# One pool for FFN operands and activations, next operands begun beside the last FFN pairs, and mixer work weighted by stage

## The chip, the cores and the metric

The kernel runs on the 8 cores of one Trainium2 chip. Each core works by itself on 2 of the 16 sequences of the batch; the cores exchange nothing. The time is the device time of one execution in microseconds, taken on the slowest core. The profile shows one execution on that core (core 0 here). A core has five engines: TensorE (PE; its weight loads are listed as PEld), VectorE (DVE), ScalarE (ACT), GpSimd (POOL) and SyncE (SP), which here issues most DMAs.

## What is computed

Two layers, each a half-weight FFN, a token mixer with four head groups, and a second half-weight FFN. The input x is (16, 2048, 1024) float32.

```python
def swiglu(h, w1, w3, w2):
    return (jax.nn.silu(h @ w1) * (h @ w3)) @ w2
...
    for l in range(DEPTH):
        h = rms_norm(x, ffn1_norm[l])
        x = x + 0.5 * swiglu(h, ffn1_w1[l], ffn1_w3[l], ffn1_w2[l])
        h = rms_norm(x, mix_norm[l])
        x = x + token_mixing(h, w_in[l], ...)
        h = rms_norm(x, ffn2_norm[l])
        x = x + 0.5 * swiglu(h, ffn2_w1[l], ffn2_w3[l], ffn2_w2[l])
```

D_FF is 2816. The mixer is an input projection; compressed, selected and sliding-window attention (group A), a gated 3-tap convolution (B), sliding-window attention with sinks (C) and multi-scale pooling (D); a norm by group; and an output projection.

## The kernel before

**Half steps.** The FFN work of a core is cut into 16 half steps, numbered 0 to 15 in the order of `steps`. One half step takes 1024 tokens (two blocks of 512) of one sequence through one FFN. Its matrix products are done by a Strassen-like scheme with seven products in place of eight: the operand is split into four quadrants, Q(hk, n) with hk the half of the 1024 features and n the token block, and four sums of quadrants T1 to T4 are made as well. So a half step needs Q11, Q21, Q22 and T1 to T4 as operands; Q12 is only used to make T1 and T3.

**Four stages of a half step.** The 22 chunks of the hidden dimension are worked as 11 pairs, 6 in a first group and 5 in a second. A half step issues 924 matmuls of 128x512 in this order: first stage, up-projections of group 1 (`w13_group(0)`, 336 matmuls); second stage, down-projection of group 1 (`w2_group(0)`, 168); third stage, up-projections of group 2 (`w13_group(1)`, 280); fourth stage, down-projection of group 2 (`w2_group(1)`, 140). The stages with down-projections also read the residual x into XP tiles, add to it on DVE (`upd`, listed as XP<-ps,XP), and write it back. Four of these XP tiles (`kept`) stay from the second stage to the fourth.

**Operands of the next half step.** `prep_ffn` makes them: for each token block a broadcast of 1/rms (`rs`: POOL copies, PE transposes, ACT copies to an FR tile), then per quadrant four loads of x (128x512 float32, 256 KB each) and four DVE instructions scalar_tensor_tensor (x times gain times 1/rms, to float16), and the sums T1 to T4 as DVE instructions of 128x2048. All of it is put into the fourth stage, one part ahead of each of the four blocks of the down-projection (`part(0)` to `part(3)`). Loads for j = 0 and 2 of each quadrant go to tiles of the pool GP, those for j = 1 and 3 to the pool XP.

**Mixer work** of one sequence and layer runs beside FFN half steps that do not depend on it. Its instructions get positions along the axis of half steps (`mixer_pos`), evenly before the change (`warp` gives back its argument with G2R = 1.0).

**Order.** The program is recorded as a graph and then put into a static order by a list scheduler (`Graph.schedule`): each engine takes, of the instructions that its model holds ready, the one with the lowest position; a DMA is held back until TensorE's FFN work has come to its position. Tiles of a pool are handed out strictly in the order in which the program text first uses them, so a tile waits for those ahead of it in its pool. SP and DVE each work their list in order: an instruction that waits holds up all behind it.

**Pools that matter here** (pages of 128 x 1 KB; XP: 2 KB): XO (28 pages) holds seven operand quadrants of 4 pages; GP (42) holds the activations of a group (7 pages a pair once its sums are made) and the x tiles of 2 pages; XP (8) holds residual and x tiles; W (35) the weights; five PSUM banks serve the FFN, three the mixer.

## Time and profile before

| what | value |
|---|---|
| time, median of 3 runs | 4813.41 us (4804.35 to 5226.68) |
| the profiled execution, its own time | 4813.68 us |
| its span on the slowest core (core 0) | 4812.6 us |
| spans of the 8 cores | 4754.4 to 4812.6 us |
| mean granted TensorE clock, core 0 | 0.979 |
| PE busy | 4521.1 us, 94% |
| DVE busy | 3501.8 us, 73% |
| ACT busy | 2359.9 us, 49% |
| POOL busy | 977.9 us, 20% |
| DMA mean rate | 202 GB/s |

The span is the time from the first to the last instruction of a core. Busy time is the union of an engine's instructions. The granted clock is 1.00 at 2.4 GHz and 0.5 at 1.2 GHz; a mean of 0.9 over a stretch is a fifth of it at the lower level.

### The profile page before, as it was taken

Reading aid. Unit: us, or ns where it says so; the run is one execution under the profiler, and the core shown is the slowest. Engines: PE = TensorE matmul, PEld = TensorE weight load, DVE = VectorE, ACT = ScalarE, POOL = GpSimd, SP = SyncE. Lnnn points to the kernel's source line nnn. Section 1 sums busy time; section 2 is a strip of 40 time slices with the busy share of each in tenths; the row PEclk is TensorE's granted clock in tenths of the full one; section 3 lists DMA queues with packets and bytes.
Section 4 is the critical chain, followed back from the end, with each engine's and each line's share of the span. In section 5 each row is a group of like instructions: output and inputs, shape, how many; then the busy total and the mean of one; then the engine's idle time right before and its main releaser. Section 6 shows DMA issues by size and latency. Waiting matters only on the chain.

```text
span 4812.6 us, 92156 instructions; the slowest of 8 cores (4754.4 to 4812.6 us)
## 1 busy us (share of the span) xinstructions
PE 4521.1 (94%) x27484; PEld 2174.6 (45%) x27484; DVE 3501.8 (73%) x7198; ACT 2359.9 (49%) x4597; POOL 977.9 (20%) x1547
## 2 busy tenths in 40 slices
PE   7879999999988999999979999999998999999999
PEld 3334445454444444444434545454444444444434
DVE  7667686867867767777657786767777867777676
ACT  3234556565534554355534555465645544556222
POOL 2112222221223122231122221121122231211000
PEclk9989999999999999999999999999999999999999
DMA  8988657654997558884586656544666887554655
GB/s 187 238 246 229 198 177 242 206 170 145 260 235 207 182 181 250 222 226 167 171 252 195 186 197 207 198 154 160 216 206 201 216 232 236 189 172 157 204 192 188
DMA packets 408758, 974.34 MB, mean 202 GB/s; under 512 B 46256, under 2 KB 46512, under 8 KB 408272
## 3 DMA queue, kind: packets, MB, share of 16 engines
q1 hardware_dynamic: 364592, 883.53, 55.2%
q0 software_dynamic: 43680, 84.92, 12.3%
q8 instruction: 234, 3.83, 0.3%
q14 instruction: 252, 2.06, 0.1%
HBM read 800.40 MB, written 252.76 MB: 219 GB/s over the span
## 4 chain that ended last, share of the span: by engine, by line
PE 78%; DMA 12%; issue 3%; DVE 3%; POOL 1%; ACT 1%; SPq 1%; DVEq 0%; ACTq 0%; POOLq 0%
PE ps L602 77%; DMA XP<-xd 2%; DMA GP<-xd 2%; DMA XM<-xd 1%; DMA xd<-XP 1%; DMA XP<-xT 1%; DMA W<-w2a 1%; DMA W<-w 1%; SPq L647 1%; DVE XP L620 1%; ACT ETP L611 1%; DVE XO L620 1%; DMA W<-s 0%; DVE MX L620 0%; DMA s<-W 0%
## 5 line engine op out<-in xcount | busy, mean ns | idle before, releaser
L602 PE MATMUL ps<-XO,W 128*128 128x512 f16 x9856 | 2317.3, 380 | 43.9 <-ACT ps L610 15.9
L602 PEld LDWEIGHTS ps<-XO,W 128*128 128x128 f16 x9856 | 925.2, 98 | 1074.8 <-issue 98.3
L602 PE MATMUL ps<-GP,W 128*128 128x512 f16 x4928 | 1193.0, 387 | 105.6 <-DVE XP L620 63.1
L611 ACT ACTIVATE ETP<-ps,RQK 128x512 bf16<-128x512 f32 (+1 forms) x1072 | 649.8, 638 | 237.0 <-PE ps L602 228.6
L620 DVE SCALAR_TENSOR_TENSOR XP<-ps,XP 128x512 f32<-128x512 f32 x768 | 519.0, 688 | 338.4 <-PE ps L602 264.6
L602 PEld LDWEIGHTS ps<-GP,W 128*128 128x128 f16 x4928 | 462.9, 99 | 638.4 <-issue 178.9
L611 ACT ACTIVATE FT<-ps 128x512 f16<-128x512 f32 x704 | 419.9, 596 | 596.6 <-PE ps L602 439.3
L602 PE MATMUL ps<-MX,WM 128*128 128x512 f16 x2944 | 695.4, 384 | 17.8 <-DVE MX L620 9.0
L620 DVE SCALAR_TENSOR_TENSOR FT<-FT,ps 128x512 f16<-128x512 f16 x704 | 481.7, 684 | 240.9 <-ACT FT L611 229.9
L618 DVE TENSOR_TENSOR W<-W 128x512 f16<-128x512 f16 (+2 forms) x1200 | 547.3, 465 | 93.0 <-DMA W<-s 38.1
L637 POOL TENSOR_SCALAR_AFFINE_SELECT ETP<-ETP 128x512 bf16<-128x512 bf16 x364 | 253.4, 699 | 1408.2 <-ACT ETP L611 1405.7
L610 ACT COPY ps<-ps 128x512 f32<-128x512 f32 x480 | 275.4, 574 | 450.5 <-PE ps L602 371.5
L602 PEld LDWEIGHTS ps<-MX,WM 128*128 128x128 f16 x2944 | 277.8, 99 | 339.3 <-issue 45.1
L618 DVE TENSOR_TENSOR ps<-ps,S 128x512 f32<-128x512 f32 x352 | 244.9, 696 | 128.2 <-PE ps L602 91.6
L618 DVE TENSOR_TENSOR FT<-ps,S 128x512 f16<-128x512 f32 x352 | 242.0, 688 | 67.9 <-PE ps L602 64.9
L610 ACT COPY S<-ps 128x512 f32<-128x512 f32 x352 | 206.3, 586 | 165.8 <-PE ps L602 163.1
L618 DVE TENSOR_TENSOR GP<-ps,FT 128x512 f16<-128x512 f32 x352 | 241.8, 687 | 60.7 <-PE ps L602 57.4
L618 DVE TENSOR_TENSOR GP<-GP 128x1024 f16<-128x1024 f16 (+1 forms) x448 | 260.4, 599 | 5.9 <-DVE GP L618 0.5
L611 ACT ACTIVATE FQ<-XP 128x512 bf16<-128x512 f32 x240 | 148.4, 628 | 162.0 <-DVE XP L620 104.8
L602 PE MATMUL ps<-QALL,KSLC 128*128 128x512 bf16 x544 | 196.4, 382 | 9.1 <-DVE STT L625 5.6
L618 POOL TENSOR_TENSOR RQK<-RQK,NHALF 128x48 f32<-128x48 f32 x16 | 129.1, 8066 | 271.2 <-DVE RQK L623 271.0
L602 PEld LDWEIGHTS ps<-VS,ETP 128*128 128x128 bf16 x2176 | 131.6, 98 | 97.0 <-issue 10.7
(159 smaller groups left out, 4014.5 us busy)
## 6 DMA issues: line engine op xcount, KB each, us to landing
W<-s SPq DMA_DIRECT2D x264, 640.0 KB, 5.1
XP<-xd SPq DMA_DIRECT2D x480, 256.0 KB, 6.8
xd<-XP SPq DMA_DIRECT2D x384, 256.0 KB, 6.4
XM<-xd SPq DMA_DIRECT2D x256, 256.0 KB, 5.8
s<-W SPq DMA_DIRECT2D x88, 640.0 KB, 7.9
WM<-swin SPq DMA_DIRECT2D x210, 256.0 KB, 5.0
W<-s SPq DMA_DIRECT2D x48, 960.0 KB, 6.7
W<-w POOLq DMA_DIRECT2D x176, 256.0 KB, 9.0
```

What stands on the lines that cost most here:

```text
L602: inst = e.matmul(out, lhsT=lhsT, rhs=rhs, start=st, stop=sp_, skip_group_check=True)
L610: return e.copy(out=a["out"], in_=a["in_"])
L611: return e.activation(func=func, **a)
L618: return e.tensor_tensor(**a)
L620: return e.scalar_tensor_tensor(**a)
L637: return e.affine_select(**a)
L647: return e.dma_start(out=out() if callable(out) else out, in_=in_() if callable(in_) else in_)
```

## The change

XO becomes another name of GP, and GP gets 71 pages (28 + 42 before). All loads for quadrants Q11 and Q12 go to XP; of Q21 and Q22 every second one still goes to GP. The first of the four parts is cut in two, `rs` and Q11, and `rs` and Q12; these two are now called in the third stage, through the list `side`, of which each FFN pair takes two entries: at entries 6 and 7 (the fourth of five pairs), or, where eight statistics of x stand ahead of them in the list (half steps 0, 1 and 2), at entries 8 and 9 (the fifth pair). The three other parts stand ahead of the first three blocks of the fourth stage, so T1 and Q21 stand ahead of the first block, Q22 and T2 ahead of the second, T3 and T4 ahead of the third (before: second, third and fourth). The mixer's positions follow a density by stage: 1.0, 1.0, 1.1 and 0.8. The very first operands are made with positions of their own.

```diff
-G2R = 1.0
+DENS = (1.0, 1.0, 1.1, 0.8)
...
-EARLY = 2
+QE = 6
+T34P = -0.5
...
         W = pool("W", 35, 512, F16)
-        XO = pool("XO", 28, 512, F16)
-        GP = pool("GP", 42, 512, F16)
+        GP = pool("GP", 71, 512, F16)
+        XO = GP
...
-                    if tiles is None and (j % 2 == 0):
+                    if tiles is None and (j % 2 == 0 and hk == 2):
                         xt = GP.tile(2)
...
-                    for x in ((("rs", 1), ("quad", 1, 1), ("rs", 2), ("quad", 1, 2)), (("T1",), ("quad", 2, 1)), (("quad", 2, 2), ("T2",)), (("T34",),))[i]:
+                    for x in ((("rs", 1), ("quad", 1, 1)), (("rs", 2), ("quad", 1, 2)), (("T1",), ("quad", 2, 1)), (("quad", 2, 2), ("T2",)), (("T34",),))[i]:
                         part(*x)
...
-            g1 = w13_group(0, early() if EARLY == 0 else ())
-            w2_group(0, g1, False, early() if EARLY == 1 else [])
-            g2 = w13_group(1, early() if EARLY == 2 else ())
+            g1 = w13_group(0)
+            w2_group(0, g1, False, [])
             nxt, part = prep_next()
-            w2_group(1, g2, True, [lambda j=j: part(j) for j in range(4)] if part is not None else [])
+            side = list(early())
+            if part is not None:
+                side += [lambda: None] * (QE - len(side)) + [lambda: part(0), lambda: part(1)]
+            g2 = w13_group(1, side)
+            w2_group(1, g2, True, [lambda j=j: part(j) for j in range(2, 5)] if part is not None else [])
             return nxt
...
-        G2F = 1.0 - 140.0 / 924
+        cuts = (0.0, 336.0 / 924, 504.0 / 924, 784.0 / 924, 1.0)
+        mass = [d * (b - a) for d, a, b in zip(DENS, cuts, cuts[1:])]
+        mass = [m / sum(mass) for m in mass]
 
         def warp(x):
             k = math.floor(x)
             u = x - k
-            d1 = (1.0 - G2R * (1.0 - G2F)) / G2F
-            return k + (u / d1 if u < d1 * G2F else G2F + (u - d1 * G2F) / G2R)
+            for i, m in enumerate(mass):
+                if u < m or i == 3:
+                    return k + min(1.0, cuts[i] + (cuts[i + 1] - cuts[i]) * u / m)
+                u -= m
...
+        G.pos = -0.6
         for n in (1, 2):
             for f in stats_from_x(0, n - 1, [tiles[(n - 1, kc)] for kc in range(8)]):
                 f()
             part("rs", n)
-            part("quad", 1, n)
-            if n == 2:
-                part("T1")
-            part("quad", 2, n)
+        G.pos = -0.5
+        part("quad", 1, 1)
+        part("quad", 2, 1)
+        G.pos = -0.55
+        part("quad", 1, 2)
+        part("T1")
+        part("quad", 2, 2)
         part("T2")
+        G.pos = T34P
         part("T34")
```

What this does to the static order is shown at half step 14, which has no mixer work in its last two stages, so that the rows are few. In the rows, `GN,FR` marks a quadrant instruction, `XP<-ps,XP` an addition to the residual, `W<-W` a sum of weights, and 128x2048 one of T1 to T4.

VectorE before, the second half of half step 14's fourth stage:

```order
L618 TENSOR_TENSOR XO<-XO 128x2048
L620 SCALAR_TENSOR_TENSOR XO<-XP,GN,FR 128x512
L620 SCALAR_TENSOR_TENSOR XP<-ps,XP 128x512
L620 SCALAR_TENSOR_TENSOR XO<-XP,GN,FR 128x512
L618 TENSOR_TENSOR W<-W 128x640 x2
L618 TENSOR_TENSOR W<-W 128x512 x2
L620 SCALAR_TENSOR_TENSOR XO<-GP,GN,FR 128x512
L620 SCALAR_TENSOR_TENSOR XO<-XP,GN,FR 128x512
L620 SCALAR_TENSOR_TENSOR XO<-GP,GN,FR 128x512 x2
L618 TENSOR_TENSOR W<-W 128x512
L620 SCALAR_TENSOR_TENSOR XO<-GP,GN,FR 128x512
```

VectorE after, the same place (the second half of the fourth stage):

```order
L621 SCALAR_TENSOR_TENSOR XP<-ps,XP 128x512 x4
L619 TENSOR_TENSOR W<-W 128x640 x2
L621 SCALAR_TENSOR_TENSOR GP<-GP,GN,FR 128x512
L619 TENSOR_TENSOR W<-W 128x512
L619 TENSOR_TENSOR GP<-GP 128x2048
L621 SCALAR_TENSOR_TENSOR XP<-ps,XP 128x512 x2
L619 TENSOR_TENSOR GP<-GP 128x2048
L621 SCALAR_TENSOR_TENSOR XP<-ps,XP 128x512
```

One quadrant instruction is left there in place of seven or eight; the others moved ahead, and the additions to the residual stand closer together.

VectorE after, in the third stage, at the fourth pair (`FT<-...`, `ps<-ps,S` and `GP<-...FT` are the pair's own instructions):

```order
L619 TENSOR_TENSOR GP<-FT 128x512
L621 SCALAR_TENSOR_TENSOR GP<-XP,GN,FR 128x512 x4
L619 TENSOR_TENSOR ps<-ps,S 128x512
L621 SCALAR_TENSOR_TENSOR FT<-FT,ps 128x512
L619 TENSOR_TENSOR W<-W 128x512 x2
L619 TENSOR_TENSOR FT<-ps,S 128x512
```

Here stands Q11 as four instructions in a row; Q12 follows in the same way one pair later. Before, no quadrant instruction stood in this stage.

SyncE before, the DMAs from the end of the third stage into the fourth (`yT<-XP` is a write of the result):

```order
L647 DMA W<-s 128x2560 x7
L647 DMA W<-s_1 128x3200 x2
L647 DMA XP<-xd 128x512 x4
L647 DMA W<-s_1 128x3200
L647 DMA yT<-XP 128x512
L647 DMA GP<-xd 128x512 x2
L647 DMA yT<-XP 128x512
```

SyncE after, the same weights and the first write of the result as marks:

```order
L648 DMA W<-s 128x2560 x3
L648 DMA XP<-xd 128x512 x4
L648 DMA W<-s 128x2560 x4
L648 DMA XP<-xd 128x512 x4
L648 DMA W<-s_1 128x3200 x2
L648 DMA XP<-xd 128x512 x2
L648 DMA W<-s_1 128x3200
L648 DMA XP<-xd 128x512 x2
L648 DMA yT<-XP 128x512
```

The first four loads for quadrants now stand behind the third of seven weight loads of the third stage, the next four behind the seventh, and eight more loads than before stand ahead of the fourth stage's first write.

## Rows read from the trace of the kernel before

**Rows 1.** Windows, fourth stages of half steps 0 to 15, then their sum.

```profile
core 0: us, PE busy (x) PEld busy (x) DVE busy (x) ACT busy (x) POOL busy (x), PEclk, DMA share, GB/s
242.20:304.10 61.90, 37.55 (x189) 15.95 (x188) 41.28 (x79) 10.94 (x19) 1.68 (x3) 0.78 0.87 256
562.40:635.10 72.70, 63.19 (x390) 29.57 (x389) 49.17 (x108) 29.19 (x55) 10.83 (x17) 0.93 0.89 269
887.50:939.30 51.80, 45.87 (x287) 21.33 (x286) 42.14 (x78) 22.96 (x45) 11.91 (x13) 0.93 0.83 266
1189.60:1237.70 48.10, 43.39 (x313) 21.07 (x312) 41.80 (x86) 26.37 (x45) 10.14 (x15) 0.96 0.85 233
1510.00:1576.50 66.50, 56.43 (x394) 29.48 (x392) 45.55 (x102) 34.34 (x75) 17.12 (x18) 0.90 0.89 261
1819.70:1876.30 56.60, 47.78 (x300) 23.20 (x299) 44.13 (x91) 22.54 (x45) 11.53 (x17) 0.91 0.85 258
2125.00:2187.50 62.50, 54.14 (x388) 26.65 (x387) 51.55 (x109) 32.84 (x62) 10.29 (x15) 0.97 1.01 302
2426.60:2501.30 74.70, 54.98 (x322) 25.46 (x320) 45.04 (x83) 25.42 (x51) 15.45 (x21) 0.86 0.93 280
2759.60:2810.60 51.00, 45.70 (x297) 21.88 (x296) 42.16 (x81) 22.29 (x40) 10.08 (x13) 1.00 0.81 275
3056.90:3116.80 59.90, 48.21 (x264) 21.38 (x263) 49.06 (x92) 18.50 (x34) 8.80 (x10) 0.86 0.74 244
3359.10:3408.00 48.90, 43.14 (x322) 21.41 (x321) 42.38 (x88) 26.93 (x47) 8.26 (x11) 0.97 0.70 234
3661.80:3723.80 62.00, 50.97 (x353) 26.50 (x351) 45.99 (x107) 30.53 (x77) 19.00 (x36) 0.89 0.85 242
3991.20:4056.80 65.60, 57.67 (x349) 26.57 (x347) 48.92 (x97) 27.05 (x51) 10.49 (x17) 0.92 0.90 269
4304.30:4353.50 49.20, 46.83 (x290) 22.63 (x289) 40.18 (x67) 18.78 (x33) 8.49 (x10) 1.00 0.82 273
4558.00:4603.00 45.00, 32.88 (x147) 13.59 (x145) 35.26 (x57) 4.39 (x8) 0.62 (x1) 0.92 0.79 261
4774.00:4805.90 31.90, 30.96 (x141) 12.97 (x139) 20.28 (x35) 2.80 (x5) 0.00 (x0) 1.00 0.72 245
sum 908.30, PE 759.69 PEld 359.62 DVE 684.89 ACT 355.85 POOL 154.71; mean PE 47.48 PEld 22.48 DVE 42.81 ACT 22.24 POOL 9.67
```

**Rows 2.** Windows, first stage of half step 12; sums of first, second, third stages.

```profile
3723.80:3838.10 114.30, 113.55 (x697) 54.40 (x696) 94.44 (x205) 64.84 (x124) 33.24 (x57) 1.00 0.83 209
...
sum 1587.70, PE 1561.03 PEld 749.54 DVE 1228.42 ACT 885.25 POOL 332.01; mean PE 97.56 PEld 46.85 DVE 76.78 ACT 55.33 POOL 20.75
...
sum 872.20, PE 826.69 PEld 401.33 DVE 531.65 ACT 312.44 POOL 169.54; mean PE 51.67 PEld 25.08 DVE 33.23 ACT 19.53 POOL 10.60
...
sum 1411.50, PE 1368.26 PEld 659.34 DVE 1049.20 ACT 794.97 POOL 304.62; mean PE 85.52 PEld 41.21 DVE 65.58 ACT 49.69 POOL 19.04
```

**Rows 3.** Groups of instructions on DVE: count, busy us, mean ns, idle before, releasers.

```profile
L620 DVE SCALAR_TENSOR_TENSOR XP<-ps,XP 128x512 f32<-128x512 f32 x768 | 519.0, 688 | 338.4 <-PE ps L602 264.6 <-DMA XP<-xd 46.7 <-DMA XP<-xT 17.1
...
L620 DVE SCALAR_TENSOR_TENSOR XO<-GP,GN,FR 128x512 f16<-128x512 f32 x136 | 102.1, 765 | 57.3 <-DMA GP<-xd 47.2 <-DMA GP<-xT 8.7 <-ACT FR L610 1.0
...
L620 DVE SCALAR_TENSOR_TENSOR XO<-XP,GN,FR 128x512 f16<-128x512 f32 x120 | 89.4, 755 | 2.5 <-DMA XP<-xd 1.9 <-DMA XP<-xT 0.5
...
L618 DVE TENSOR_TENSOR XO<-XO 128x2048 f16<-128x2048 f16 x64 | 77.7, 1217 | 0.7
```

**Rows 4.** Timeline of DVE and PE late in half step 14's fourth stage.

```profile
4590.40 0.75 DVE L620 SCALAR_TENSOR_TENSOR XO<-GP,GN,FR 128x512 f16<-128x512 f32 x1 [2.07 <-DMA GP<-xd]
...
4593.90 4.73 PE L602 MATMUL ps<-GP,W 128*128 128x512 f16 x15 [9.03 <-DVE XP L620]
```

**Rows 5.** Tile view of FR: count, shortest/median/longest ns, first and last start.

```profile
L620 DVE SCALAR_TENSOR_TENSOR XO<-GP,GN,FR x136: 722/747/1698, 20.5 to 4591.4; 128x512 f16<-128x512 f32 x136
```

**Rows 6.** The page, part 6: issues, KB each, us to landing.

```profile
XP<-xd SPq DMA_DIRECT2D x480, 256.0 KB, 6.8
```

## The prediction

> **What bounds the kernel now.** I read the windows view first, with a stretch for each of the four stages of each half step. In a row, the length minus PE's busy time is PE's idle time, and the length times (1 - PEclk) is the work that PE lost at the lower clock level. The fourth stages [rows 1] last 908.3 us together and PE is busy for 759.7, so it idles 148.6 us there. Their lengths times (1 - PEclk) add 73.9 us. Together 222.5 us are lost in these sixteen stages, 24% of their time. The other stages lose little for their length: PE idles 26.7 us of 1587.7 in the first stages, 45.5 of 872.2 in the second and 43.2 of 1411.5 in the third [rows 2]. So the change works where the loss is.
>
> Why there? Take half steps 1 to 13, which have mixer work beside them [rows 1]. Leaving out half steps 0, 14 and 15, the stage lasts (908.3 - 61.9 - 45.0 - 31.9) / 13 = 59.2 us. PE is busy (759.7 - 37.6 - 32.9 - 31.0) / 13 = 50.6 us, of which 56.7 / 13 = 4.4 is clock loss, so its own work takes 46.3 us. DVE is busy (684.9 - 41.3 - 35.3 - 20.3) / 13 = 45.2 us, 98% of what PE needs. In the first stages the same ratio is 1228.4 / 1561.0 = 79%, in the second 64%, in the third 77% [rows 2]. An engine that has to deliver PSUM banks back in turn and has no slack passes each of its own waits on to PE.
>
> And it has waits of its own: the quadrant instructions that read GP tiles stood idle 47.2 + 8.7 = 55.9 us for their loads, those that read XP tiles 2.4 us [rows 3]. Half step 14 shows how that reaches PE: at 4590.40 a quadrant instruction starts 2.07 us late for its load, additions to the residual stand behind it, and PE, which needs the bank that such an addition frees, sits idle for 9.03 us until 4593.90 [rows 4]. Half step 14 has no mixer work in this stage, and still loses 12.1 us idle and 3.6 to the clock [rows 1].
>
> **The change, part by part.** The profiled execution took 4813.68 us, the median of the runs is 4813.41; the sum is made against the first and holds for both.
>
> Quadrants Q11 and Q12. Eight quadrant instructions of 0.765 or 0.755 us [rows 3], 6.1 us in all, leave the fourth stage for the third, and 8 loads of 256 KB, 2.1 MB, with them. The order shows it for half step 14: the quadrant instructions stand at the fourth and fifth pair, and their loads behind the third and the seventh of seven weight loads. That holds for half steps 3 to 14. In 0 to 2 the statistics fill the list and the two parts come at the fifth pair, so that the move is short. Every load of Q11 and Q12 is now an XP load issued a pair or more ahead, and half of the GP loads, those that waited, are gone.
>
> Density. The fourth stage gets 0.8 of its mixer work. Against half step 14's stage, which has none, DVE's mixer work is 45.2 - 35.3 = 9.9 us, PE's 46.3 - (32.9 - 3.6) = 17.0 us. A fifth of it, 2.0 and 3.4 us, goes to the third stage; it does not vanish, so on PE it is worth nothing by itself.
>
> Fourth stage after: DVE 45.2 - 6.1 - 2.0 = 37.1 us beside PE's 42.9, a ratio of 86% where it was 98%. What that gives I take from the sixteen rows, since the trace has no such stage. Idle and clock loss together are 6.6, 10.3, 5.3, 7.3 and 2.4 us in half steps 3, 6, 8, 10 and 13 (mean 6.4), and 14.6, 9.5, 16.7, 13.9, 30.2, 20.1, 17.8, 13.1 and 15.7 us in 1, 2, 4, 5, 7, 9, 11, 12 and 14 (mean 16.8) [rows 1]. The order and the work are nearly alike in both kinds; late loads make the difference. If the nine become like the five, that is 9 x (16.8 - 6.4) = 94 us. The least is half of the waits on GP loads, 28 us, with the 6.1 us of DVE hidden. The most is that all fourteen come to 3.5 us: they lose 183.5 us now, so 183.5 - 49 = 134 us. I take 94: the waits go nearly whole, while the mixer's own short waits, which the five also have, stay.
>
> Half step 0 loses 24.4 + 13.6 = 38.0 us in its fourth stage at a PEclk of 0.78 [rows 1]. Its quadrants hardly move in order; I take 10 us, between 0 and 20.
>
> Third stage. By the means of its sum row DVE goes from 65.6 to 65.6 + 6.1 + 1.6 = 73.3 us and PE from 85.5 to 85.5 + 2.8 = 88.3 us, 83% (1.6 and 2.8 are the mixer's 2.0 and 3.4 us, spread over 16 half steps). The first stage of half step 12 stands at the same 94.4 / 113.6 = 83%, and PE idles 0.75 us of 114.3 there [rows 2]. So the work is hidden; what it costs is a load that lands late under it, or two DVE instructions in a row ahead of a bank that PE wants. I take 1 us for each half step, 15 us; from 0 to 28 (2 us each).
>
> One more thing weighs on DVE there. Of the 136 quadrant instructions with GP tiles the median took 747 ns and the longest 1698 ns [rows 5]; POOL is busy 304.6 / 1411.5 = 22% of the third stages and 154.7 / 908.3 = 17% of the fourth [rows 1, 2]. If 22% of eight instructions are longer by 1698 - 747 = 0.95 us, that is 1.7 us of DVE time for each of 14 half steps, 24 us, which I hold to be hidden at 83%. The Trainium skill (SBUF — State Buffer, Who interferes with whom) says that a DVE instruction with two SBUF inputs contends with a GpSimd instruction that reads SBUF, and that one blocks the other for a whole instruction; the quadrant instruction is such a one, so the rule speaks against moving it to where POOL works more, and the long ones agree with it. Were each such block passed on to PE, the third stage would cost 24 us in place of 15 and the sum below would be 4734 in place of 4725; the rows show too few long ones for that.
>
> One pool. The static order settles who waits for a page; 71 pages hold exactly the operands (28), five pairs' activations (35) and Q11 and Q12 (8), so the last sums of group 2 and T1 wait for the old operands' pages. A part of a microsecond at the head of the fourth stage is in the 15 us. XO and GP as one name cost nothing on the chip. The first operands are the same instructions in almost the same order: 0, within 3 us either way.
>
> Sum: 4813.7 - 94 - 10 + 15 = 4725 us. With 134 + 20 saved and nothing paid 4660, with 28 saved and 28 paid 4814.
>
> **The rivals.**
> First, the gain goes deeper. With 12 points of DVE slack the short waits shrink too and all fourteen stages lose 3.5 us, as the stages of half steps 13 (2.4) and 8 (5.3) do now [rows 1]: 4813.7 - 134 - 10 + 12 = 4682. For it: the second stages, at 64%, mostly lose less than that. Against: ACT and POOL have waits in the mixer that no DVE slack removes.
>
> Second, the transfers stay the bound. The rows' lengths times their GB/s are 15.6 MB for a stage of half steps 1 to 13; less 2.1 MB of loads and 0.8 MB of the mixer's (a fifth of 15.6 - 11.7, the latter half step 14's), 12.7 MB remain. The forecast's stage of 42.9 + 5.5 = 48.4 us needs 262 GB/s, which is what these stages move now at a DMA share of 0.7 to 1.0; the most was 302 at 1.01 [rows 1]. If it stays at the 243 of half steps 9 and 11, the stage takes 52.3 us and loses 9.4: the gain is 183.5 - 132 = 52, and the time 4813.7 - 52 - 10 + 15 = 4767. Against it stands that half steps 8 and 13 move 275 and 273 at a share of 0.82. The Trainium skill (HBM Reference, Specifications) gives about 358 GB/s to each core with both of a pair streaming; by that 12.7 MB take 35.5 us (an estimate), less than PE's 42.9, and this rival falls away. The rows, with a share of 1.01 at 302, do not bear out so much, and I keep it.
>
> Third, the wait moves into the third stage and grows. Four XP tiles are held by `kept`, so the second four loads are only issued once Q11 has been read; an XP load takes 6.8 us in the median [rows 6]. If the four instructions of Q12 stand in DVE's list ahead of their data, the pair's own instructions behind them wait, PE runs out of its five banks, and the clock falls as it does in the fourth stage. A landing of 6.8 us and the fourth stage's 4.4 us of clock loss, for each of 14 half steps, are 157 us: 4725 + 157 = 4882. It decides from 89 / 14 = 6.4 us for each half step. Against it: in half step 14's order Q12 stands a whole pair behind Q11 (in some other half steps it stands nearer), and what is late by a part of a landing costs a part of this.
>
> Fourth, that the change does not do what it says is excluded for 12 half steps by the order.
>
> **How the numbers follow.** The forecast 0.42, the deeper gain 0.40, crowded transfers 0.11, the moved wait 0.07. A measurement of this kernel tells about 2% from no change, here 96 us: 4717. The forecast and the crowded case lie within that, the deeper gain is beyond it, and of the moved wait I put 0.04 beyond 4910 and 0.03 within. Faster by over 2%: 0.40; within: 0.42 + 0.11 + 0.03 = 0.56; slower: 0.04. The range goes from 4655, the sum with all bounds in its favour, to 4800, past the crowded case and short of the moved wait.
>
> **What would show it.** In the profile after, PE's idle time in the fourth stages should fall from 148.6 to about 75 us and their PEclk loss from 74 to about 40; quadrant instructions should wait under 20 us for loads in place of 58; DVE's share there should fall while the third stages keep PE idle under 60 us. The forecast is wrong if the fourth stages' idle time stays over 110 us with residual or weight loads as the releaser (second rival), or if it falls and the third stages' rises by as much (third).

## The result, and the profile after

| kernel | time, median | ratio to before, 95% interval |
|---|---|---|
| changed kernel | 4801.0 us (before beside it: 4822.4) | 0.9944 [0.9922, 0.9967] |
| the same again, on another chip (e16) | 4921.0 us (before beside it: 4818.1) | 0.9915 [0.9878, 0.9953] |

The change gives 0.56 % (0.85 % the second time), 27 to 41 us, where 89 us were forecast. The ratios leave out executions in which the cores of one die ran at a lower clock, which is why a median can stand far from them; the profiles of e6 and e16 are of such executions, and of e6 only cores 4 to 7 are read, of e16 cores 0 to 3.

The profiled execution of the changed kernel took 4773.1 us (before 4813.68); its slowest core is core 3. The windows view, cut at its own stage borders: four of the fourth stages (half steps 0, 7, 11 and 14) and their sum. It answers to [rows 1].

```profile
258.00:307.90 49.90, 38.26 (x189) 15.63 (x190) 36.70 (x71) 11.14 (x20) 1.69 (x3) 0.86 0.88 266
...
2418.60:2474.00 55.40, 48.27 (x268) 21.39 (x269) 37.92 (x72) 22.19 (x38) 12.78 (x11) 0.94 0.89 258
...
3633.60:3691.90 58.30, 50.69 (x363) 26.99 (x362) 42.52 (x102) 30.60 (x77) 16.94 (x33) 0.88 0.84 237
...
4527.40:4563.00 35.60, 31.66 (x140) 13.02 (x141) 31.52 (x53) 3.37 (x6) 0.00 (x0) 1.00 0.81 282
...
sum 783.60, PE 703.74 PEld 333.52 DVE 622.57 ACT 322.61 POOL 130.17; mean PE 43.98 PEld 20.85 DVE 38.91 ACT 20.16 POOL 8.14
```

PE's idle time there is 783.6 - 703.7 = 79.9 us, where 148.6 were before; the lengths times (1 - PEclk) of the sixteen rows add 32.5 us, where it was 73.9. Together 222.5 became 112.4. The same view of the first, second and third stages, sums, with the third stage of half step 0 ahead of the third; they answer to [rows 2].

```profile
sum 1616.80, PE 1581.39 PEld 759.24 DVE 1233.39 ACT 895.44 POOL 332.55; mean PE 98.84 PEld 47.45 DVE 77.09 ACT 55.97 POOL 20.78
...
sum 878.20, PE 828.73 PEld 401.99 DVE 532.30 ACT 311.30 POOL 172.99; mean PE 51.80 PEld 25.12 DVE 33.27 ACT 19.46 POOL 10.81
...
173.90:258.00 84.10, 67.70 (x352) 29.72 (x352) 60.44 (x125) 30.65 (x54) 14.58 (x26) 0.91 0.96 233
...
sum 1459.60, PE 1393.14 PEld 669.58 DVE 1103.18 ACT 816.51 POOL 317.89; mean PE 87.07 PEld 41.85 DVE 68.95 ACT 51.03 POOL 19.87
```

With the clock loss of the rows, the slowest core lost 42.7, 63.6, 87.5 and 112.4 us in the four kinds of stage, where before it lost 30.8, 53.9, 57.8 and 222.5. So 110.1 us are gained in the fourth stages, 29.7 given back in the third, 21.6 in the first and second. The rest of the stages' time, PE's busy time at full clock, went from 4414.7 to 4431.9, another 17.2 back, for the same 27484 matmuls. The balance is -110.1 + 29.7 + 21.6 + 17.2 = -41.6 us, against a span shorter by 40.6. (The rows give PEclk to two decimals, which alone can shift such a sum by one or two us.)

The groups of DVE instructions (count, busy us, mean ns, idle before, releasers), as in [rows 3]; a quadrant instruction now writes GP, since XO is GP.

```profile
L621 DVE SCALAR_TENSOR_TENSOR XP<-ps,XP 128x512 f32<-128x512 f32 x768 | 520.2, 688 | 338.3 <-PE ps L603 273.2 <-DMA XP<-xd 41.0 <-DMA XP<-xT 14.9
...
L621 DVE SCALAR_TENSOR_TENSOR GP<-XP,GN,FR 128x512 f16<-128x512 f32 x180 | 130.2, 759 | 9.6 <-DMA XP<-xT 5.4 <-DMA XP<-xd 2.2 <-PE ps L603 2.0
...
L619 DVE TENSOR_TENSOR GP<-GP 128x2048 f16<-128x2048 f16 x64 | 78.9, 1239 | 0.1
...
L621 DVE SCALAR_TENSOR_TENSOR GP<-GP,GN,FR 128x512 f16<-128x512 f32 x76 | 58.3, 784 | 21.4 <-DMA GP<-xd 18.8 <-ACT FR L611 2.3 <-DMA GP<-xT 0.3
```

Quadrant instructions wait 18.8 + 0.3 + 5.4 + 2.2 = 26.7 us for loads, where they waited 58. The timeline shows both ends of it: at the end of half step 0's third stage, and in half step 14's fourth stage, the place of [rows 4].

```profile
248.15 0.75 DVE L621 SCALAR_TENSOR_TENSOR GP<-XP,GN,FR 128x512 f16<-128x512 f32 x1 [2.98 <-DMA XP<-xT]
...
255.82 1.47 DVE L621 SCALAR_TENSOR_TENSOR GP<-XP,GN,FR 128x512 f16<-128x512 f32 x2 [2.27 <-DMA XP<-xT]
...
257.81 0.42 DVE L619 TENSOR_TENSOR GP<-FT 128x512 f16<-128x512 f16 x1
258.04 0.58 PE L603 MATMUL ps<-GP,W 128*128 128x512 f16 x1 [10.45 <-DVE GP L619]
...
4553.60 3.57 PE L603 MATMUL ps<-GP,W 128*128 128x512 f16 x15 [0.48 <-DVE XP L621]
```

The waits view says what PE stood idle for. Its line on additions to the residual, over the whole span of the slowest core (idle us in total, times, longest), before and after:

```profile
PE ps L602 <- DVE XP L620: 65.5, 35, 14.1
...
PE ps L603 <- DVE XP L621: 34.2, 32, 4.0
```

This is the wait that [rows 4] show once: PE needs a bank that an addition frees, and the addition comes late. Its total fell by half, and its longest from 14.1 to 4.0 us.

In half step 14 the wait of 9.03 us on PE is gone; the longest there is now 0.90. In half step 0 the early quadrant stands in DVE's list ahead of the pair's own instructions, its load is late, and PE stands idle for 10.45 us: the third rival, in one half step. There the loss moved from the fourth stage (38.0 to 18.6) to the third (8.9 to 24.0).

### The profile page after: what moved, and what is told of

It reads as the page before. It is cut to its first block, busy times and chain, and to the rows that moved or that the text cites. A ratio compares the mean times of both kernels' runs of the same rounds, so it can differ in the third digit from the quotient of the medians.

```text
span 4772.0 us, 92127 instructions; the slowest of 8 cores (4719.7 to 4772.0 us)
## 1 busy us (share of the span) xinstructions
PE 4512.5 (95%) x27484; PEld 2169.2 (45%) x27484; DVE 3496.9 (73%) x7198; ACT 2357.2 (49%) x4597; POOL 970.7 (20%) x1547
## 4 chain that ended last, share of the span: by engine, by line
PE 77%; DMA 12%; DVE 4%; issue 3%; POOL 1%; ACT 1%; SPq 1%; DVEq 0%; ACTq 0%; POOLq 0%
PE ps L603 76%; DMA XP<-xd 3%; DMA XM<-xd 2%; DMA W<-w2a 1%; SPq L648 1%; DMA xd<-XP 1%; DMA GP<-xd 1%; DMA xd<-XM 1%; DVE XP L621 1%; DMA XP<-xT 1%; DVE GP L619 1%; DMA W<-s 1%; DMA W<-w2b 0%; DVE GP L621 0%; DMA s<-W 0%
## 5 line engine op out<-in xcount | busy, mean ns | idle before, releaser
L603 PE MATMUL ps<-GP,W 128*128 128x512 f16 x14784 | 3499.5, 383 | 131.5 <-DVE XP L621 33.6
L603 PEld LDWEIGHTS ps<-GP,W 128*128 128x128 f16 x14784 | 1387.6, 98 | 1696.4 <-issue 266.2
L619 DVE TENSOR_TENSOR GP<-GP 128x1024 f16<-128x1024 f16 (+2 forms) x512 | 335.4, 672 | 6.3 <-DVE GP L619 0.9
L612 ACT ACTIVATE MQ<-XM 128x512 bf16<-128x512 f32 x128 | 80.5, 629 | 191.2 <-DVE XM L619 142.7
L648 POOL DMA_DIRECT2D W<-w x176 | 96.8, 553 | 325.8 <-PE ps L603 210.1
```

The lines of the kernel that those rows point to most:

```text
L603: inst = e.matmul(out, lhsT=lhsT, rhs=rhs, start=st, stop=sp_, skip_group_check=True)
L612: return e.activation(func=func, **a)
L619: return e.tensor_tensor(**a)
L648: return e.dma_start(out=out() if callable(out) else out, in_=in_() if callable(in_) else in_)
```

## The experiments

Each number of this table but the ratio is a mean over the eight cores of the profiled execution (of e6, and of before in brackets, over cores 4 to 7), from the windows view of each core: DVE's busy time in the third and the fourth stages, and what PE lost (its idle time plus clock loss) in the first and second together, the third, the fourth. The lost columns leave out what stretches at a granted clock of 0.81 took, which some cores had in the profiles of e1 to e5 and e14 (6 to 30 us in the mean of the eight cores; the last section shows such stretches). The expected texts of later runs quote some losses with them in: 82 and 83.5 us for e1's third and fourth stages, 230.0 for e3's fourth.

| kernel | ratio, 95% interval | DVE 3rd | DVE 4th | lost 1st+2nd | 3rd | 4th |
|---|---|---|---|---|---|---|
| before | 1 | 1048 (1048) | 685 (685) | 90.5 (89.6) | 48.1 (44.5) | 194.7 (189.0) |
| changed | 0.9944 [0.9922, 0.9967] | 1103 | 621 | 105.6 | 75.1 | 97.7 |
| e1 move only | 0.9895 [0.9878, 0.9913] | 1105 | 620 | 108.0 | 80.7 | 81.7 |
| e2 density only | 1.0009 [0.9977, 1.0042] | 1049 | 691 | 91.2 | 58.6 | 174.5 |
| e3 pool and loads | 1.0107 [1.0031, 1.0183] | 1039 | 705 | 103.1 | 46.3 | 228.3 |
| e4 density 0.82 | 0.9940 [0.9911, 0.9969] | 1113 | 617 | 99.7 | 84.0 | 94.4 |
| e5 pool only | 1.0010 [0.9982, 1.0039] | 1041 | 676 | 104.4 | 57.1 | 185.8 |
| e6 DVE in third | 1.0083 [1.0052, 1.0115] | 1105 | 690 | 90.4 | 85.5 | 202.9 |
| e7 late start | 0.9945 [0.9926, 0.9964] | 1081 | 638 | 107.7 | 60.3 | 134.5 |
| e8 spread | 0.9959 [0.9939, 0.9978] | 1078 | 656 | 96.3 | 80.7 | 130.8 |
| e9 operand-page loads | 0.9958 [0.9935, 0.9980] | 1098 | 617 | 102.0 | 81.7 | 105.4 |
| e10 separate pools | one execution, none | 1058 | 673 | 104.1 | 65.5 | 159.1 |
| e11 three early parts | 0.9948 [0.9928, 0.9969] | 1136 | 588 | 106.4 | 118.1 | 76.6 |
| e12 density 1.2 | 0.9993 [0.9969, 1.0016] | 1101 | 611 | 108.5 | 99.8 | 116.9 |
| e13 density 0.9 | 0.9929 [0.9900, 0.9958] | 1101 | 630 | 98.2 | 80.2 | 105.7 |
| e14 density 1.1 | 0.9963 [0.9931, 0.9995] | 1095 | 631 | 104.5 | 85.0 | 113.5 |
| e15 density 0.99 | 0.9885 [0.9826, 0.9944] | 1104 | 621 | 100.6 | 77.7 | 81.5 |
| e16 changed again (cores 0 to 3) | 0.9915 [0.9878, 0.9953] | 1103 | 621 | 108.8 | 69.0 | 97.3 |

Two cautions. Each kernel has one profile; the changed kernel alone has two, and on the same cores 0 to 3 its first lost 107.1, 76.9 and 96.7 us where e16 lost 108.8, 69.0 and 97.3, so a difference under some 8 us in such a column means little. And e1 was measured on the chip of e1 to e4 only; when a later run is set against it, that goes over each one's ratio to the kernel before on its own chip, and the changed kernel's two ratios, on two chips, are 0.3 % apart.

**The parts of the change (e1 to e4, one chip).** e1 is the changed kernel without the density:

```diff
-DENS = (1.0, 1.0, 1.1, 0.8)
+DENS = (1.0, 1.0, 1.0, 1.0)
```

> The changed kernel with all four densities at 1.0: the two quadrants are made in the third stage, the mixer lies evenly as before. Theory 1 (the move gives the gain, by late loads and DVE time leaving the fourth stage): PE's loss in the fourth stages (idle time plus clock loss, mean of the 8 cores, 195 us before and 98 after) stays near 110, and the mean span of the cores is some 40 us under the kernel before; ratio near 0.995. Theory 2 (the density gives it): the loss goes back to about 170 and the ratio to 0.998 or more. Theory 3 (every new static order lands some 20 us higher or lower): no relation.

It is faster than the changed kernel: 0.9895, 51 us below before, more than theory 1 said. Its slowest core's sums of the third and the fourth stages:

```profile
sum 1446.10, PE 1381.05 PEld 663.22 DVE 1105.95 ACT 800.72 POOL 306.81; mean PE 86.32 PEld 41.45 DVE 69.12 ACT 50.04 POOL 19.18
...
sum 772.60, PE 706.92 PEld 335.87 DVE 618.73 ACT 325.52 POOL 126.44; mean PE 44.18 PEld 20.99 DVE 38.67 ACT 20.35 POOL 7.90
```

DVE is busy for 618.7 us in the fourth stages without the density, 622.6 with it, and for 1106 and 1103 in the third. So the density moved no DVE time out of the fourth stage.

e2 is the kernel before with the change's `DENS` and `warp` alone.

```diff
+DENS = (1.0, 1.0, 1.1, 0.8)
...
+            for i, m in enumerate(mass):
+                if u < m or i == 3:
+                    return k + min(1.0, cuts[i] + (cuts[i + 1] - cuts[i]) * u / m)
+                u -= m
```

> The kernel before with the mixer's density of 1.0, 1.0, 1.1, 0.8 alone; pools, loads and quadrants stay. Theory 1: the fourth stages lose about 180 us in place of 195, since a fifth of the mixer's DVE work leaves and the late loads stay; ratio 0.998 to 1.000. Theory 2: the loss falls to about 110 us, ratio near 0.995.

The ratio is 1.0009: the density alone gives nothing, and again no DVE time moved (685 to 691 us in the fourth stages). These lose 20 us less than before, which theory 1 comes near to, and the third stages 10 us more.

e3 is the kernel before with the merged pool and the loads of the change, the four parts staying in the fourth stage.

```diff
-        XO = pool("XO", 28, 512, F16)
-        GP = pool("GP", 42, 512, F16)
+        GP = pool("GP", 71, 512, F16)
+        XO = GP
...
-                    if tiles is None and (j % 2 == 0):
+                    if tiles is None and (j % 2 == 0 and hk == 2):
```

> The kernel before with one pool of 71 pages and with all loads of Q11 and Q12 through XP; all parts stay in the fourth stage and the mixer lies evenly. If late loads alone made the loss (theory 1a), the waits of quadrant instructions for GP loads fall from 56 us to about 25, and the fourth stages lose about 130 us in place of 195; ratio near 0.995. If the DVE time is needed as well (theory 1b), the waits fall but the loss stays at 170 or more; ratio 0.998 to 1.000.

The ratio is 1.0107, so the kernel is slower. The tile view of FR gives what the quadrant instructions waited for, and the windows of the slowest core the sum of the fourth stages:

```profile
  DMA XP<-xd: 19.1, 14
  DMA GP<-xd: 16.1, 12
...
  DMA XP<-xT: 7.4, 6
  DMA GP<-xT: 3.5, 5
...
sum 930.90, PE 775.98 PEld 362.30 DVE 706.08 ACT 363.05 POOL 148.82; mean PE 48.50 PEld 22.64 DVE 44.13 ACT 22.69 POOL 9.30
```

The waits for quadrant loads add up to 46.1 us on this core, where they were 58, and yet the fourth stages lose more (228.3 against 194.7), with more DVE time in them. The test of theory 1a is weak, though: in the fourth stages, in the mean of the eight cores, these waits are 41.1 us against 43.9, so they hardly fell. And six cores of this profile had a clock of 0.81 for a while (324 us on its slowest), so that a part of the 1.07 % is not the kernel's.

e4 is the changed kernel with a fourth weight of 0.82.

```diff
-DENS = (1.0, 1.0, 1.1, 0.8)
+DENS = (1.0, 1.0, 1.1, 0.82)
```

> The changed kernel with the fourth density at 0.82 in place of 0.80, which means next to nothing for any engine's load but gives another static order. If the order's luck is small (theories 1 and 2), the ratio to the kernel before is 0.994 within 0.002 and the loss by stage as in the changed kernel (46, 60, 75 and 98 us). If it is large (theory 3), the ratio differs from 0.994 by 0.004 or more, and the losses of single stages by more than 10 us.

The ratio is 0.9940, as the changed kernel's. The third stages lose 9 us more and the first and second 6 less, under the 10 us of theory 3 (only with the stretches at 0.81 the third stages differ by 17.8).

**Pool, DVE time, and the place of the parts (e5 to e8, one chip).** e5 is the first hunk of e3's diff alone.

> The kernel before with the merge of the two pools alone (71 pages in place of 42 + 28); loads, parts and order rules as before. e3 (merge, and the eight quadrant loads of the first half into XP in place of the operand pool) was slower, 1.0107, with 230.0 us of PE idle and clock loss in the fourth stages against 194.7 before (means of the eight cores). Theory A: the loads did it (XP has eight pages, and activations and quadrants then queue for them): this kernel stands at 0.999 to 1.003, fourth stages at 185 to 200 us. Theory B: the merge did it (activations take the pages that the operands used to find free, so operand tiles come later): 1.006 to 1.011, fourth stages above 215 us.

The ratio is 1.0010, theory A: the merge by itself costs nothing that shows. So, by exclusion, e3's slowdown came with the loads through XP; in lost time the two differ by 30 us, 0.6 %, less than the ratios' 1.0 %.

e6 adds 96 instructions to the kernel before, beside the FFN pairs of the third stage; they write a scratch tile that nothing reads.

```diff
+            def extra():
+                for _ in range(4):
+                    dve("stt", 0.748, ["SCA", "GN"] + rkey(xops["B11"][0]), ["SCA"], out=SCA[:, 0:256].bitcast(F16), in0=SCA[:], scalar=GN[:, 0:1],
+                        in1=lambda: rhs_ap(xops["B11"][0]), op0=ALU.mult, op1=ALU.mult)
+            if 3 <= step <= 14:
+                side = [lambda: None] * 6 + [extra, extra]
```

> The kernel before with eight more VectorE instructions in the third stage of each of half steps 3 to 14, four at each of two pairs, of the quadrants' form and size (0.75 us), reading a pair's operand and writing a scratch tile that nothing reads: 96 in all, 72 us of VectorE. It asks what VectorE time costs in the third stage when nothing else is changed. Theory A, crowding (the third stage of the changed kernel lost 27 us more than before, for 3.4 us more VectorE time in each of 13 half steps, 44 us: 0.6 us for each us): 43 us more, 1.009 (1.006 to 1.013), nearly all in the third stages. Theory B, the third stage has room for VectorE and the 27 us came from something else (the moved loads, half step 0, order): 1.000 to 1.003.

The ratio is 1.0083, theory A. Third stages of core 4, before and e6:

```profile
sum 1403.80, PE 1366.04 PEld 657.62 DVE 1047.83 ACT 793.91 POOL 299.99; mean PE 85.38 PEld 41.10 DVE 65.49 ACT 49.62 POOL 18.75
```

```profile
sum 1449.60, PE 1383.62 PEld 668.03 DVE 1105.16 ACT 796.23 POOL 309.83; mean PE 86.48 PEld 41.75 DVE 69.07 ACT 49.76 POOL 19.36
```

57.3 us more DVE time in stages where DVE was at 75% made them 45.8 us longer, 0.8 each (in idle and clock loss, over cores 4 to 7, 41.0 / 57.2 = 0.7). There was no free room. (The expectation's 0.6 counts thirteen half steps; over all sixteen the changed kernel's 27 us stand against 54 us of DVE time, 0.5.) The fourth stages lose 14 us more as well.

e7 is e1 with the parts of half steps 0 to 2 left in the fourth stage.

```diff
-            if part is not None:
+            if part is not None and step > 2:
...
+            if part is not None and step <= 2:
+                w2_group(1, g2, True, [lambda: (part(0), part(1)), lambda: part(2), lambda: part(3), lambda: part(4)])
```

> e1 (the change with even densities) with the parts of half steps 0 to 2 left in the fourth stage, so that only the twelve later half steps are changed. In the changed kernel half step 0 lost 14.6 us in the third stage and gained 15.7 in the fourth. Theory A (in half step 0 the loss is only shifted; the move gains nothing there): the same as e1, 0.988 to 0.991. Theory B (the early half steps carry a part of the gain of 51 us like the others, 3 of 15, some 10 us): 0.991 to 0.993. Theory C (the early parts of half step 0 cost more than they give, as its wait of 10.45 us for a quadrant's load says): 0.986 to 0.988.

The ratio is 0.9945, above the range of theory B: the move has its gain in the early half steps too. It lies mostly in 1 and 2: third and fourth stage together lose 11.3 and 3.6 us in e1, 17.3 and 12.0 in e7. In half step 0 it is 41.7 against 46.7, so there the loss is mostly shifted, as theory A says. These add some 20 us of the 24 by which e7 stands above e1.

e8 sets e1's two early parts further apart.

```diff
-                side += [lambda: None] * (QE - len(side)) + [lambda: part(0), lambda: part(1)]
+                late = len(side) > QE
+                side += [lambda: None] * (QE - len(side)) + [lambda: part(0)] + ([] if late else [lambda: None]) + [lambda: part(1)]
```

> e1 with the two early parts a pair apart (at the entries 6 and 8 of the third stage's list in place of 6 and 7), in half steps 3 to 14; the last one then stands at the end of the third stage. Theory A (the third stage's 27 us are crowding by two parts that follow one another): the third stages lose 10 to 15 us less than e1's 82, and the time is 0.986 to 0.988. Theory B (what counts is only how much VectorE time the third and the fourth stage have): as e1, 0.988 to 0.991. Theory C (the later part is not ready when the fourth stage starts, and its wait comes back there): 0.992 or more, with fourth stages above 95 us against e1's 83.5.

The ratio, 0.9959, and the fourth stages' loss of 131 us lie where theory C said. Third and fourth stages of its slowest core:

```profile
sum 1435.50, PE 1369.65 PEld 663.11 DVE 1078.39 ACT 788.41 POOL 305.50; mean PE 85.60 PEld 41.44 DVE 67.40 ACT 49.28 POOL 19.09
...
sum 833.70, PE 733.33 PEld 340.52 DVE 656.56 ACT 333.18 POOL 140.34; mean PE 45.83 PEld 21.28 DVE 41.03 ACT 20.82 POOL 8.77
```

Of the 65 us of DVE time that e1 took out of the fourth stages 36 are back, and 49 us of loss with them. But theory C's mechanism, a later part that PE waits for, is not what the traces show. Of the DVE time that is back only 6 us are quadrants; 22 are the mixer's and 9 sums of weights. PE's waits for additions to the residual are as short as e1's (35.9 and 34.9 us over the slowest core's span). And 21 of the 49 us lie in half step 4 alone. The order of the other work changed with the parts' place; why that costs so much stays open.

**What the move needs, and how far it goes (e9 to e12, one chip).** e9 is e1 with the loads of before.

```diff
-                    if tiles is None and (j % 2 == 0 and hk == 2):
+                    if tiles is None and (j % 2 == 0):
```

> e1 with the loads of the first half's quadrants where they were before (in pages of the operand pool, two of four, in place of XP's eight pages). e3 minus e5 priced the loads through XP at 1.0 % (1.0107 against 1.001) while the parts stand in the fourth stage, where the drains of the outputs take XP's pages too. Theory A (XP's pages are short beside the moved parts as well): 0.980 to 0.986, and less idle in the fourth stages than e1's 83.5 us. Theory B (moved into the third stage, where no drain takes XP, the loads cost nothing): as e1, 0.987 to 0.991. Theory C (71 pages are short once two early operands and their loads stand in them): 0.992 or more.

The ratio is 0.9958, in theory C's range: with early parts, loads through XP are worth some 0.5 % (over two chips), the opposite of their sign in e3. That 71 pages are short is the likely reason; no run shows it.

e10 is e1 with the two pools apart (the first hunk of e3's diff, undone): 28 pages of operands and 42 of activations, which the expected text names the other way round.

> e1 with the two pools kept apart (42 pages of operands, 28 of activations): the move and the loads, without the merge. Theory A (an early quadrant needs pages that the activations' pool has not yet given back, so the move lives on the merge): the third stages lose more than 110 us against e1's 82, 0.996 or more. Theory B (the merge is only bookkeeping; it alone measured 1.001 in e5): as e1, 0.987 to 0.992; the loss of 17 us in the first and second stages, if the merge's, is gone.

There is one execution to go by, 4814.2 us, where those of before beside it have a mean of 4823.5. Neither theory named what its profile shows. The windows of its slowest core:

```profile
sum 1407.40, PE 1364.73 PEld 658.09 DVE 1057.91 ACT 793.27 POOL 310.41; mean PE 85.30 PEld 41.13 DVE 66.12 ACT 49.58 POOL 19.40
...
sum 852.20, PE 727.31 PEld 342.52 DVE 675.26 ACT 326.92 POOL 127.67; mean PE 45.46 PEld 21.41 DVE 42.20 ACT 20.43 POOL 7.98
```

What its quadrant instructions waited for, from the tile view of FR, and PE's waits for additions to the residual:

```profile
  DMA GP<-xd: 14.0, 12
...
  DMA XP<-xd: 4.6, 3
  DMA GP<-xT: 3.1, 2
...
  DMA XP<-xT: 1.2, 2
...
PE ps L603 <- DVE XP L621: 69.0, 32, 20.2
```

Not all early parts ran early: 78 quadrant instructions stand in the third stages, where e1 has 112 and before 4 (means of the eight cores). The fourth stages hold 53 us more DVE time than e1's; 29 of these are quadrants, 14 sums of weights. The quadrant instructions wait for loads for 14.0 + 4.6 + 3.1 + 1.2 = 22.9 us only, less than in the changed kernel, and the fourth stages still lose 159 us; PE's waits for additions are as long as before the change. So the merge, worth nothing by itself, is needed for most of the move's gain, as far as one execution shows.

e11 calls three parts early in half steps 3 to 14.

```diff
+                n = 3 if not side else 2
+                side += [lambda: None] * (QE + 2 - n - len(side)) + [lambda j=j: part(j) for j in range(n)]
```

> e1 with one more part early (T1 and the quadrant of the second half for the first chunk), in half steps 3 to 14: three parts beside the last three pairs of the third stage. VectorE time moved out of the fourth stage was worth 111 us for 65 us moved in e1 (1.7 each), and cost 34 us for 57 us in the third (0.6 each, and 0.6 in e6). Theory A (the same rates hold on): some 45 us more are moved, 50 us less, 0.979 to 0.983. Theory B (the gain saturates: of 83.5 us left in the fourth stages little waits for quadrants, while the cost in the third goes on): 0.988 to 0.993.

The ratio is 0.9948, worse than both theories: beyond e1 the rates turn. 31 us less DVE time in the fourth stages gives 5 us there, 30 us more in the third costs 37.

e12 weighs the other way.

```diff
-DENS = (1.0, 1.0, 1.0, 1.0)
+DENS = (1.0, 1.0, 0.9, 1.2)
```

> e1 with the mixer's work weighted the other way: density 1.2 in the fourth stage and 0.9 in the third (the changed kernel has 0.8 and 1.1 and stands at 0.9944, e1 with even weights at 0.9895). Theory A (with less mixer work beside its products, TensorE waits in the fourth stage for the mixer's own chains, so more of it helps): the fourth stages lose no more than e1's 83.5 us and the time is 0.984 to 0.989. Theory B (even weights are near the best; the engines are then fullest in the fourth stage again): 0.992 to 0.997, fourth stages above 95 us. Theory C (the weights only shuffle the order, each shuffle some 10 us either way): 0.987 to 0.993.

The ratio is 0.9993, on theory B's side and beyond its range; the fourth stages lose 116.9 us. DVE's time in them did not rise with the weight: it is 611 us against e1's 620.

**Is it the density, or luck of the order (e13 to e16, one chip)?** The edits are the weights alone, (1.0, 1.0, 1.05, 0.9), (1.0, 1.0, 0.95, 1.1) and (1.0, 1.0, 1.005, 0.99); e16 is the changed kernel itself.

> The changed kernel with half of its density: 1.05 in the third stage and 0.9 in the fourth (1.1 and 0.8 before; e1 with even weights measured 0.9895, the changed kernel 0.9944). Theory A (a smooth price of the density): between them, 0.991 to 0.993. Theory B (each alteration of the order shuffles losses by some 0.5 %, whatever its sign and size): anywhere from 0.989 to 0.997, with losses in other half steps than the changed kernel's.

> e1 with the density half way to e12's, 0.95 in the third stage and 1.1 in the fourth (e12, 0.9 and 1.2, measured 0.9993). Theory A (smooth price from even weights): 0.992 to 0.996. Theory B (shuffling): anywhere from 0.989 to 1.000, in no order with the size of the weight.

> e1 with weights within one per cent of even: 1.005 in the third stage and 0.99 in the fourth. As a density this is nothing; as a change of the order it swaps some neighbours among the mixer's instructions. Theory A (smooth price): as e1, 0.988 to 0.991. Theory B (e1 is a lucky order): 0.992 to 0.996.

> The changed kernel as it is, on the chip of e13 to e15, since chips may differ and e1 was measured on another one than the changed kernel. If the difference of 0.5 % to e1 is the kernel's: 0.992 to 0.997. If it was the chip's: 0.987 to 0.991.

By the fourth stage's weight the ratios are 0.9944 and 0.9915 (0.8), 0.9940 (0.82), 0.9929 (0.9), 0.9885 (0.99), 0.9895 (1.0), 0.9963 (1.1) and 0.9993 (1.2). The mean span of the eight cores scatters less than that of the slowest. By it the gains, each against before on the same chip, are 45 us (0.8, e16), 34 (0.82), 34 (0.9), 59 (0.99), 53 (1.0), 19 (1.1) and 7 (1.2). Weights near even are the best on two chips. e15's order differs from e1's (DVE's lists differ in a third of their places) and gains as much, so e1 is not one lucky order.

A smooth price, theory A, is not shown. 0.8 gains 11 us more than 0.9 on the same chip, and while e13 and e15 lie in the ranges of that theory, e14's 0.9963 lies just above; the order's own ups and downs have a part in it. The price at 0.8 or 0.82 is 14 us on one chip (e16 against e15) and 19 on another (e4 against e1). e16's 0.9915 falls between the two ranges of its expectation, and its interval reaches into both: of the 0.5 % between the changed kernel's first measurement and e1, 0.3 to 0.4 % are the kernel's, the rest may be the chip's.

## Why the prediction was wrong

**The step that failed.** The sum credits 104 us to the fourth stages and charges 15 us in the third and nothing anywhere else. The credit came out, 110.1 us on the slowest core. The charges failed. The third stage's 15, taken because VectorE's work was held to be hidden at 83%, measured 29.7. The first and second stages and PE's own busy time were put at nothing without a reason; they measured 21.6 and 17.2. And the density, put at nothing on PE, takes back 14 to 19 us of what the move gives. The price of the third stage is shown by an experiment (e6); why the other terms arise stays open.

**The fourth stage: the size was right, its reason only in part.** The path is the one that the prediction read in half step 14: PE's waits for late additions to the residual fell from 65.5 to 34.2 us, while e10, where the gain mostly fails to come, has 69.0. What makes the additions late is less clear. "Late loads make the difference" does not hold for quadrant loads alone: in the fourth stages e10's quadrants wait as little as the changed kernel's (16.3 and 16.5 us in the mean of the eight cores, 43.9 before), and e10 loses 61 us more. DVE's busy time goes with the loss over the whole range: 705, 685, 676, 673, 656, 638, 621, 620 us (e3, before, e5, e10, e8, e7, changed, e1) stand beside 228, 195, 186, 159, 131, 135, 98, 82 us lost, from before to e1 113 / 65 = 1.7 us for each us of DVE. That is not a price of DVE time, though. Among the kernels with early parts it fails: e12, with 611 us, loses 117, and e11, with 588, hardly less than e1. A stage that lasts longer also takes in more of the other work: 13 of the 20 us that e3 has more than before are the mixer's. And no run adds DVE time to the fourth stage alone, as e6 does to the third, so cause and effect are not told apart there.

That the size fits is in part luck. The forecast's stage had DVE at 37.1 us beside PE's 42.9, 86%. The same working on the profile after gives 41.1 beside 44.4, 93%: half of the relief, and all of the gain. The expected idle (about 75) came out at 79.9, the clock loss (about 40) at 32.5, the load waits (under 20) at 26.7.

**The density: the step that was wrong in kind.** "A fifth of it, 2.0 and 3.4 us, goes to the third stage" did not happen on DVE (1103 and 621 us with it, 1105 and 620 without; 1049 and 691 in e2). PE's busy time at full clock in the fourth stages is 678 us in e1 and 673 in the changed kernel, 5 us where 14 times 3.4 were counted. A density moves positions, and the scheduler still places an instruction when its inputs are ready; that the mixer's chains end up where they did, in another order, is the likely reading, not a shown one. The changed kernel's fourth stages lose 16 us more than e1's and e15's in both of its profiles. Why a weight that moves no DVE time costs something was not settled.

**The third stage: a mis-sized term.** +15 was counted (0 to 28), 29.7 measured. "So the work is hidden" at 83% was read from one first stage, half step 12's; e6 shows that a us of DVE time costs 0.7 to 0.8 us in the third stages. At that price the 54 us that came over are some 40 us, more than was lost; half step 0's wait (15.1 of the 29.7) is a mere shift, as its fourth stage gained 19.4. PE's idle time in the third stages, 66.5 us, passed the 60 that the prediction allowed.

**What the sum left out.** First and second stages lose 21.6 us more (15 in the mean of the eight cores). New positions alone do not do it: e2 loses 91.2 us there and e6 90.4, where before lost 90.5 and 89.6. The merge alone has 104.4 (e5), the move and its loads without the merge 104.1 (e10), and the kernels with early parts 96 to 109. Which part does it, and how, stays open. The 17.2 us more of PE time at full clock (some 10 in the mean of the eight cores) has the same count of matmuls. It comes with the early parts: every kernel that has them stands at 4431 to 4444 us in the mean of the cores read, and before, e2, e3, e5 and e6 at 4417 to 4426. The trace models the ends of matmuls, and whether this is real time inside them stays open.

**The rivals.** The third rival came true in one half step of sixteen; as a whole it is excluded, as the third stages lose 29.7 us more and not 157. (Half step 7 has a wait of 6.77 us on PE at the same place, but its quadrant instructions wait for no load there; DVE's list is full.) The second is excluded: of PE's idle time in the fourth stages the largest part ends on DVE, and the fourth stages of half steps 1 and 12 move 299 and 295 GB/s. The deeper gain did not come: in e11, with 588 us of DVE time, the fourth stages lose no more than 5 us less than in e1, so other waits hold what is left. (This rival's sum has +12 for the third stages where the forecast's has +15, with no reason given; 3 us change nothing here.)

The sum as it should have been, for the slowest core: -110 in the fourth stages (counted -104), +30 in the third (+15), +22 in the first and second (0), +17 of PE time (0).

## What to carry to other kernels

Before crediting a move of work with a waiting load that it removes, look for a kernel that has the short wait without the move; here e10's quadrants waited as little as the changed kernel's, and its fourth stages lost 61 us more. An engine at 75% in a stage of a static order is not free: measure its price with dummy instructions before counting work as hidden. And a change that bundles a move with a new weighting should be tried without the weighting first: here the move with even or nearly even weights (e1, e15) has the best times, 0.9895 and 0.9885, on two chips.

## What the runs showed of the hardware

Neighbouring cores differ in pairs. The cores view of the changed kernel's profiled execution:

```profile
core 0: 4763.4 us, clock 0.985
core 1: 4719.7 us, clock 0.988
core 2: 4732.1 us, clock 0.987
core 3: 4772.0 us, clock 0.984
core 4: 4759.4 us, clock 0.985
core 5: 4732.1 us, clock 0.987
core 6: 4724.2 us, clock 0.988
core 7: 4754.2 us, clock 0.987
```

In each pair (0 and 1, 2 and 3, and so on) one core is behind by 44, 40, 27 and 30 us; in e1's profiled execution by 43, 24, 47 and 39, and in the profile of before by 12, 21, 28 and 42. Which of the two it is changes from one execution to the next. The one behind had its transfers land later: over all of them a mean of 6.64 us from issue to landing on core 0 against 6.45 on core 1, 6.69 on core 3 against 6.57 on core 2. The sign is the same in all twenty pairs of the profiles of before, the changed kernel, e1, e9 and e15; whether the later landings are the cause is not shown. The time is taken on the slowest core, so it pays the worse half of each pair: the slowest core of before stands 22 us over the mean of the eight.

Two neighbouring cores were at times given a third clock together. In the profiles of before and of the changed kernel every record of the granted clock is 1.00 or 0.50. In those of e1 to e5 and e14 some pairs had records of 0.81 for some 160 us, while other cores went on as usual. e3 had this twice on cores 6 and 7; core 6 with the stretch between, and the first stretch on core 5 (PEclk is the third number from the end):

```profile
374.00:535.00 161.00, 160.14 (x810) 71.31 (x809) 106.42 (x229) 67.64 (x131) 39.98 (x64) 0.81 0.69 196
536.00:636.00 100.00, 89.97 (x621) 46.12 (x619) 67.25 (x159) 55.74 (x125) 22.57 (x46) 0.97 0.75 203
637.00:798.00 161.00, 158.99 (x795) 69.96 (x794) 106.09 (x209) 73.08 (x133) 31.12 (x39) 0.81 0.48 149
...
374.00:535.00 161.00, 153.22 (x942) 73.28 (x940) 113.97 (x246) 78.87 (x162) 49.13 (x78) 0.99 0.74 216
```

By its length times (1 - PEclk) such a stretch costs its core 0.19 of 160 us, some 30 us (an estimate). What brings it on is not shown.

A quadrant instruction is sometimes held up for a whole microsecond: in the tile view of FR the GP form has a median of 746 ns and a longest of 1752.

```profile
L621 DVE SCALAR_TENSOR_TENSOR GP<-GP,GN,FR x76: 736/746/1752, 20.1 to 4550.6; 128x512 f16<-128x512 f32 x76
```

All twelve quadrant instructions of this core that took over 900 ns ran beside a POOL instruction; of the 244 others 55 did. That agrees with the rule of the Trainium skill (SBUF — State Buffer, Who interferes with whom) by which a DVE instruction with two SBUF inputs contends with a GpSimd instruction that reads SBUF. But it was not what the third stage paid for: the form that moved there, the one with XP tiles, has a mean of 759 ns where it had 755.
